# Expert weights in whole rows, 16 KB to a partition, and one turn of the activations per item

## The chip, the cores and the metric

One core of a Trainium2 chip runs the whole program. The metric is device time in microseconds for one execution, the median of the runs shown.

## The reference

The reference is one inference step of a two-layer trunk for 384 tokens (128 of context, 256 of a latent grid) of width 1024. Layer 0 mixes with attention and has a dense feed-forward part; layer 1 mixes with recurrent parts and ends in a mixture of eight experts, two per token:

```python
D_MODEL = 1024; N_EXPERTS = 8; TOP_K = 2; FF_EXPERT = 2048
# per token and chosen expert e, x of width 1024:
h = jax.nn.silu(x @ moe_w1[e]) * (x @ moe_w3[e])   # 1024 -> 2048
y = h @ moe_w2[e]                                  # 2048 -> 1024
```

All is computed in fp32. The change touches the experts only. Their weights are 8 MB for each of w1, w3 and w2 of one expert.

## The kernel before, in words

Tokens are routed first: each of the 384 tokens is written to two of the slots of a table in memory, 128 slots to an *item*. There is one item for each expert, and more for experts with over 128 tokens; this input has ten items in all. `item(w)` stands once for each engine (ScalarE L1002, TensorE L1422, VectorE L1977, GpSimd L629), unrolled for the eight experts and in a loop for the rest. The engines follow the order that is written out by hand in these functions and meet in semaphores.

The weights of an item come in twelve *panels* of 2 MB, 128 partitions by 4096 numbers (`e_source`, L352; `e_load`, issued by SyncE at L519). Panels 0 to 7 are w1 and w3: for g, the left or right half of the 2048 hidden columns, w1 in two panels and w3 in two, each 4 blocks of 128 rows by 1024 columns, so that a partition gets four pieces of 4 KB. Panels 8 to 11 are w2, in four pieces of 4 KB too. They go through a ring of four slots (three in `ring`, one in `arena`): panel j+4 is issued when TensorE has counted both halves of panel j in `half_used`.

A weight is not used as it lands. ScalarE writes the high part of each half panel, rounded to fp32r, to one of six buffers (`split_hi`, L993), VectorE overwrites the half with the rest (`split_lo`, L1967), and TensorE multiplies high by high, high by low and low by high (L1448): 24 matmuls of 128x128 by 128x512 a panel, 288 an item. ScalarE and VectorE are two panels ahead: at step j of their lists they split panel j+2.

The activations are handled between the splits. Rows of tokens are in `xg_tok`; TensorE turns them by eight transposes of 128x128 (`turn_xg`, L1405) after panel 10 of the item before, and ScalarE and VectorE split them into `xgh` and `xgl`. After panels 0 and 1 of a half g, ScalarE takes Silu of banks 0 and 1 (L1023); after panels 2 and 3 VectorE multiplies by banks 2 and 3 (L1992). In VectorE's list this product stands at step 3 (and 7), behind the split of panel 5 (and 9). TensorE turns the product (`turn_act`, L1418) after panel 4 for g = 0 and after panel 8 for g = 1, in eight transposes each; L1029 and L2000 split the result into `aeh` and `ael`. Panels 8 to 11 accumulate the answers in banks 6 and 7, ScalarE reads them out (L1010), and GpSimd stores them (L634) and loads the next item's rows (L632), one after the other, both by SWDGE.

```python
if j in (3, 7):                                   # VectorE, item(w), before
    g = j // 4
    dve.wait_ge(esilu_ready, w * 2 + (g + 1))
    dve.wait_ge(half_used, w * (2 * ITEM) + 2 * (j + 1))
```

Of the kernel before, what the change touches and what calls it, by code (L numbers as in the profile page):

```python
# [24 lines left out]
ALU = mybir.AluOpType  # L25
ACT = mybir.ActivationFunctionType
AX = mybir.AxisListType

P = 128
# [66 lines left out]
def trunk_step(nc, I, O):  # L96
    with ExitStack() as ctx:
# [133 lines left out]
        sil_e = jk[:, :, :].rearrange("p a b -> p (a b)")  # L231
# [183 lines left out]
        esilu_ready, eprod_ready = sem("esilu_ready"), sem("eprod_ready")  # L415
# [88 lines left out]
        def _(sp_):  # L504
# [10 lines left out]
            def e_load(w, e, j):  # L515
# [3 lines left out]
                sp_.dma_start(e_panel(j).rearrange("p (k n) -> p k n", k=4), e_source(e, j))\  # L519
# [133 lines left out]
        def _(act):  # L653
# [341 lines left out]
            def xg_hi(w):  # L995

                for b in range(2):
                    act.wait_ge(xg_turned, w * 2 + (b + 1))
                    act.activation(xgh[:, 4 * b:4 * b + 4, :], bank[4 + b][:, :].rearrange("p (k s) -> p k s", k=4),
                                   ACT.Copy).then_inc(xgh_ready, 1)  # L1000

            def item(w):  # L1002

                for j in range(ITEM):
                    if j == ITEM - 1:
# [3 lines left out]
                        for b in range(2):  # L1009
                            act.activation(og[:, 512 * b:512 * b + 512], bank[6 + b][:, :], ACT.Copy)\  # L1010
# [6 lines left out]
                    if j in (1, 5):  # L1017
                        g = j // 4
                        act.wait_ge(half_used, w * (2 * ITEM) + 8 * g + 4)
                        if not (isinstance(w, int) and w == 0 and g == 0):  # L1020
                            act.wait_ge(eprod_ready, w * 2 + g)
                        for b in range(2):
                            ins = act.activation(sil_e[:, 512 * b:512 * b + 512], bank[b][:, :], ACT.Silu)  # L1023
                        ins.then_inc(esilu_ready, 1)
                    if j in (4, 8):
                        g = (j - 4) // 4
                        for b in range(2):
                            act.wait_ge(act_turned, w * 4 + (2 * g + b + 1))
# [1025 lines left out]
```

## Time and profile before

| | us |
|---|---|
| median of 3 runs (1870.27, 1870.84, 1877.77) | 1870.84 |
| the profiled execution | 1869.45 |
| its span, first to last instruction | 1867.8 |
| the stage of the experts in it, from 1112 to 1830 | 718 |
| mean granted clock, share of full | 0.934 |

The profiled execution is 1.65 us longer than its span, which is what lies around the instructions. Its time lies 1.4 us below the median. Windows and timelines count microseconds from the span's start. PE is TensorE's matmuls and transposes, PEld its weight loads, DVE VectorE, ACT ScalarE, POOL GpSimd and SP SyncE.

### The profile page before, as it was taken

The numbers are of one execution on the slowest core, as the hardware profiler recorded it, in microseconds if no ns is written. First come the engines' busy times: TensorE is split into PE (matmuls) and PEld (weight loads), VectorE is DVE, ScalarE is ACT, GpSimd is POOL, SyncE is SP. The second block draws the span as 40 slices with busy tenths as digits, with TensorE's granted clock in tenths as the row PEclk, the third lists the DMA queues.
The fourth block names the chain that finished last, engine by engine and source line by source line (L and its number), as shares of the span: only waits on it lengthen the run. The fifth ranks groups of instructions, "written<-read, shape, count | busy, mean of one in ns | idle before, by whom it ended". The sixth has DMA issues, their size and how long they took to land.

```text
span 1867.8 us, 17205 instructions
## 1 busy us (share of the span) xinstructions
PE 1591.2 (85%) x6774; PEld 1145.1 (61%) x6774; DVE 964.7 (52%) x1160; ACT 771.2 (41%) x864; POOL 73.5 (4%) x122
## 2 busy tenths in 40 slices
PE   1399979896999999598986649999999999999991
PEld 0164535536999644454453438787877877877871
DVE  0111044423333000456853358778888888787885
ACT  0120034423222000334311247667667667776663
POOL 0411000000000000100000020000000000000001
PEclk9999999898999999799957869999999999999996
DMA  8724678821344223122200329999999999998993
GB/s 308 224 78 162 243 266 311 302 62 46 118 135 136 97 106 104 53 90 91 73 26 4 135 90 366 384 334 381 379 339 374 376 362 357 377 361 341 376 372 143
DMA packets 154779, 414.83 MB, mean 222 GB/s; under 512 B 12340, under 2 KB 39760, under 8 KB 154576
## 3 DMA queue, kind: packets, MB, share of 16 engines
q1 hardware_dynamic: 132640, 377.50, 54.6%
q0 software_dynamic: 7344, 27.79, 3.9%
q10 hardware_dynamic: 14720, 8.50, 1.7%
q8 instruction: 52, 0.85, 0.2%
q14 instruction: 23, 0.19, 0.0%
HBM read 391.74 MB, written 22.95 MB: 222 GB/s over the span
## 4 chain that ended last, share of the span: by engine, by line
PE 74%; DVE 9%; DMA 7%; ACT 4%; ACTq 3%; issue 2%; POOL 1%; DVEq 0%; POOLq 0%; SPq 0%
PE bank L1448 28%; PE bank L1265 10%; PE bank L1114 8%; PE bank L1277 6%; DMA ring<-in_moe_w_dram 5%; PE bank L1149 5%; PE bank L1117 4%; PE bank L1067 2%; DVE ring_parts L1967 2%; ACTq L683 2%; PE bank L1213 1%; PE bank L1418 1%; PE bank L1087 1%; PE bank L1243 1%; ACT ht_parts L993 1%
## 5 line engine op out<-in xcount | busy, mean ns | idle before, releaser
L1448 PE MATMUL bank<-arena_parts 128*128 128x512 f32 x1520 | 401.6, 392 | 0.7 <-DVE arena_parts L1974 0.6
L1967 DVE TENSOR_TENSOR ring_parts<-ring,arena_parts 128x2048 fp32r<-128x2048 f32 x124 | 278.4, 2287 | 95.9 <-ACT arena_parts L993 95.9
L1448 PEld LDWEIGHTS bank<-arena_parts 128*128 128x128 f32 x1520 | 284.8, 189 | 63.2 <-issue 3.1
L993 ACT ACTIVATE arena_parts<-ring 128x2048 fp32r<-128x2048 f32 x124 | 230.6, 1912 | 98.6 <-DMA ring<-in_moe_w_dram 94.2
L1448 PE MATMUL bank<-ring_parts,arena_parts 128*128 128x512 f32 x720 | 225.0, 394 | 0.0
L1114 PE MATMUL bank<-ht,ring 128*128 128x384 f32 x512 | 165.9, 486 | 0.0
L1448 PEld LDWEIGHTS bank<-ring_parts,arena_parts 128*128 128x128 f32 x720 | 137.1, 190 | 29.3
L1114 PEld LDWEIGHTS bank<-ht,ring 128*128 128x128 f32 x512 | 97.1, 190 | 67.1
L1265 PE MATMUL bank<-xn_parts,arena_parts 128*128 128x384 f32 x352 | 118.3, 336 | 4.4 <-DVE ht_parts L1665 4.4
L1265 PE MATMUL bank<-xn_parts,ring_parts 128*128 128x384 f32 x352 | 118.3, 336 | 0.0
L1265 PE MATMUL bank<-ht_parts,arena_parts 128*128 128x384 f32 x352 | 118.2, 336 | 0.0
L1277 PE MATMUL bank<-ring,arena 128*128 128x512 f32 x264 | 113.5, 592 | 0.7 <-issue 0.7
L1448 PE MATMUL bank<-ht_parts,arena_parts 128*128 128x512 f32 x320 | 97.0, 405 | 0.0
L1967 DVE TENSOR_TENSOR arena_parts<-arena,arena_parts 128x2048 fp32r<-128x2048 f32 x40 | 89.8, 2285 | 5.6 <-ACT arena_parts L993 5.6
L1448 PE MATMUL bank<-xn_parts,arena_parts 128*128 128x512 f32 x320 | 92.1, 389 | 0.0
L1277 PEld LDWEIGHTS bank<-ring,arena 128*128 128x128 f32 x264 | 50.1, 190 | 63.6 <-issue 63.6
L1527 DVE TENSOR_TENSOR ssum<-ss 128x3 f32<-128x3 f32 x4 | 0.7, 163 | 169.5 <-ACT xn L751 169.5
L993 ACT ACTIVATE arena_parts<-arena 128x2048 fp32r<-128x2048 f32 x40 | 74.6, 1910 | 22.9 <-DMA arena<-in_moe_w_dram 20.2
L1117 PE MATMUL bank<-ring,ht 128*128 128x512 f32 x192 | 83.0, 593 | 0.0
L1967 DVE TENSOR_TENSOR ring_parts<-ring,ht_parts 128x2048 fp32r<-128x2048 f32 x30 | 68.7, 2289 | 23.2 <-ACT ht_parts L993 23.2
L1671 DVE TENSOR_TENSOR arena<-arena,bank 128x384 f32<-128x384 f32 x22 | 12.2, 554 | 132.1 <-PE bank L1265 132.1
L751 ACT ACTIVATE xn<-bank 128x512 f32<-128x512 f32 x18 | 10.6, 599 | 164.3 <-PE bank L1277 117.9
(326 smaller groups left out, 2105.4 us busy)
## 6 DMA issues: line engine op xcount, KB each, us to landing
ring<-in_moe_w_dram SPq DMA_DIRECT2D x92, 2048.0 KB, 9.4
arena<-in_moe_w_dram SPq DMA_DIRECT2D x30, 2048.0 KB, 9.8
ring<-in_mod_w_dram SPq DMA_DIRECT2D x24, 2048.0 KB, 9.3
ring<-in_ff_w_dram SPq DMA_DIRECT2D x23, 1024.0 KB, 7.6
ring<-in_w_in_even_dram SPq DMA_DIRECT2D x6, 2048.0 KB, 9.8
ring<-in_w_in_odd_dram SPq DMA_DIRECT2D x6, 2048.0 KB, 7.8
ring<-in_ff_w_dram SPq DMA_DIRECT2D x5, 2048.0 KB, 7.8
routed<-arena POOLq DMA_DIRECT2D x1, 7168.0 KB, 20.8
```

The lines of the kernel that those rows point to most:

```text
L683: act.dma_start(shear[:, :, k_, :], bass.AP(tensor=I["b_rpb"].tensor, offset=(k_ + 4) * 31 + 15, ap=[[465, B_HEADS], [-1, GRID_W], [1, GRI ...
L993: act.activation(whi_moe[n_ % E_WHI], e_half(j, h), ACT.Copy).then_inc(whi_ready, 1)
L1067: ins = pe.matmul(bank[mod_bank(m)][q:q + 32, :], sc[:, k, :], w[:, k, :], start=(k < 4), stop=(k >= 4), skip_group_check=True)
L1087: ins = pe.transpose(bank[k % 4][:, P * t:P * t + P], xn[:, t, P * k:P * k + P], ident)
L1114: ins = pe.matmul(bank[i % 4][:, 0:T], w[:, k, n0:n0 + P], ht[:, k, :], start=(k == 0), stop=(k == KD - 1))
L1117: ins = pe.matmul(bank[i % 4][:, :], ht[:, k, P * t:P * t + P], w[:, k, :], start=(k == 0), stop=(k == KD - 1))
L1149: ins = pe.matmul(bank[2 * t + j][:, :], lhs, w[:, k, :], start=(k == 0), stop=(k == KD - 1))
L1213: pe.matmul(bank[j % 4][:, 0:k1 - k0], q_, k_, start=True, stop=True).then_inc(scores_done, 1)
L1265: ins = pe.matmul(bank[6 + g][:, 0:T], lhs[:, k % 4, c_], rhs[:, k, :], start=(k == 0 and lhs is wh and rhs is hth), stop=(k == KD - 1 and ...
L1277: ins = pe.matmul(bank[2 * t + n_][:, :], actt[:, f, P * t:P * t + P], w[:, f % 4, 512 * n_:512 * n_ + 512], start=(f == 0), stop=(f == KF ...
L1448: ins = pe.matmul(bank[base + b][:, :], lhs[:, c_, :], rhs[:, k, 512 * b:512 * b + 512], start=(first and h == 0 and k == 0 and n_ == 0), ...
L1967: dve.tensor_tensor(e_half(j, h, low=True), e_half(j, h), whi_moe[(2 * j + h) % E_WHI], ALU.subtract).then_inc(wlo_ready, 1)
```

## The change

The panels keep their size and number, and get another content. Panels 0 to 3 are w1 whole, panels 4 to 7 w3 whole, in order (j + 2) mod 4 of four blocks of 256 rows; a partition gets two adjacent rows of 2048, 16 KB in one piece. A panel of w2 gives a partition four adjacent rows of 1024, 16 KB too. Half h of a panel is one row of 2048 for w1 and w3, that is one contraction of 128 with four banks of 512. So w1 fills banks 0 to 3 and w3 banks 4 to 7. Because a partition holds adjacent rows, the transposes take every second number of `xg_tok` and every fourth of the hidden values.

Silu is taken once an item, of four banks, at ScalarE's step 4. Panel 7 is worked bank by bank: after each of its first three banks TensorE signals `w3_done`, VectorE multiplies in place (`product`), and TensorE turns the hidden values of a bank in four transposes (`turn_hidden`) one bank behind; the fourth is turned in the middle of panel 8. The products stand in VectorE's list at step 7, the first two behind the split of the first half of panel 9, the other two behind its second half. The answers go to banks 4 and 5, the rows of the next item to 6 and 7.

```diff
...
         a_tok = carve(D)
-        sil_e = jk[:, :, :].rearrange("p a b -> p (a b)")
+        hidden = [jk[:, 0, :], jk[:, 1, :], a_tok[:, 0:512], a_tok[:, 512:1024]]
         xg_tok = xn[:, 0, :]
...
             if j < UP:
-                g, m, kk = j // 4, (j % 4) // 2, j % 2
-                w_ = (I["moe_w1"], I["moe_w3"])[m][0, e].rearrange("o (k p) n -> p (o k) n", p=P)
-                return w_[:, 4 * kk:4 * kk + 4, D * g:D * g + D]
-            w_ = I["moe_w2"][0, e].rearrange("o (k p) n -> p (o k) n", p=P)
-            return w_[:, 4 * (j - UP):4 * (j - UP) + 4, :]
+                w_ = (I["moe_w1"], I["moe_w3"])[j // 4][0, e].rearrange("o (j p r) n -> p (o j) (r n)", p=P, r=2)
+                return w_[:, (j + 2) % 4:(j + 2) % 4 + 1, :]
+            w_ = I["moe_w2"][0, e].rearrange("o (j p r) n -> p (o j) (r n)", p=P, r=4)
+            return w_[:, j - UP:j - UP + 1, :]
...
                     sp_.wait_ge(half_used, w * (2 * ITEM) + 2 * (j - E_RING + 1))
-                sp_.dma_start(e_panel(j).rearrange("p (k n) -> p k n", k=4), e_source(e, j))\
+                sp_.dma_start(e_panel(j).unsqueeze(1), e_source(e, j))\
                    .then_inc(e_panel_in[j % E_RING], 16)
...
                     act.wait_ge(xg_turned, w * 2 + (b + 1))
-                    act.activation(xgh[:, 4 * b:4 * b + 4, :], bank[4 + b][:, :].rearrange("p (k s) -> p k s", k=4),
+                    act.activation(xgh[:, 4 * b:4 * b + 4, :], bank[6 + b][:, :].rearrange("p (k s) -> p k s", k=4),
                                    ACT.Copy).then_inc(xgh_ready, 1)
+
+            def hidden_hi(w, q):
+
+                act.wait_ge(act_turned, w * 4 + (q + 1))
+                act.activation(aeh[:, 4 * q:4 * q + 4, :], bank[q][:, :].rearrange("p (f s) -> p f s", f=4),
+                               ACT.Copy).then_inc(aeh_ready, 1)
...
                         for b in range(2):
-                            act.activation(og[:, 512 * b:512 * b + 512], bank[6 + b][:, :], ACT.Copy)\
+                            act.activation(og[:, 512 * b:512 * b + 512], bank[4 + b][:, :], ACT.Copy)\
                                .then_inc(og_ready, 1)
...
                             split_hi(w + 1, j + 2 - ITEM, h)
-                    if j in (1, 5):
-                        g = j // 4
-                        act.wait_ge(half_used, w * (2 * ITEM) + 8 * g + 4)
-                        if not (isinstance(w, int) and w == 0 and g == 0):
...
+                        if j == 8:
+                            hidden_hi(w, 2 + h)
+                    if j == 4:
+                        act.wait_ge(half_used, w * (2 * ITEM) + 8)
+                        if not isinstance(w, int) or w:
+                            act.wait_ge(act_turned, w * 4)
+                        for b in range(4):
+                            act.activation(hidden[b], bank[b][:, :], ACT.Silu).then_inc(esilu_ready, 1)
+                    if j == 7:
+                        hidden_hi(w, 0)
+                        hidden_hi(w, 1)
                     if j == 10:
...
                     pe.wait_ge(gb_kept, 8)
-                else:
-                    pe.wait_ge(ael_ready, w * 4)
+                xg = xg_tok.rearrange("p (j s r) -> p j r s", j=4, r=2)
                 for b in range(2):
-                    for k in range(4):
-                        ins = pe.transpose(bank[4 + b][:, P * k:P * k + P],
-                                           xg_tok[:, 512 * b + P * k:512 * b + P * k + P], ident)
+                    for k in range(4 * b, 4 * b + 4):
+                        ins = pe.transpose(bank[6 + b][:, P * (k % 4):P * (k % 4) + P], xg[:, (k // 2 + 2) % 4, k % 2, :], ident)
                     ins.then_inc(xg_turned, 1)
...
-            def turn_act(w, g):
-
-                pe.wait_ge(eprod_ready, w * 2 + (g + 1))
-                if g:
...
+            def turn_hidden(w, q):
+
+                pe.wait_ge(eprod_ready, w * 4 + (q + 1))
+                v = hidden[q].rearrange("p (s r) -> p r s", r=4)
+                for k in range(4):
+                    ins = pe.transpose(bank[q][:, P * k:P * k + P], v[:, k, :], ident)
+                ins.then_inc(act_turned, 1)
...
-                for j in range(ITEM):
-                    g, m, kk = j // 4, (j % 4) // 2, j % 2
-                    base = 6 if j >= UP else 2 * m
-                    first, last = (j == UP, j == ITEM - 1) if j >= UP else (kk == 0, kk == 1)
-                    if j == UP and not (isinstance(w, int) and w == 0):
+                def split_done(j, h):
+                    pe.wait_ge(wlo_ready, w * (2 * ITEM) + (KF + 2 * j + h + 1))
+
+                def up_mm(j, h, b, lhs, rhs, first, last):
+                    return pe.matmul(bank[4 * (j // 4) + b][:, :], lhs[:, 2 * (j % 4) + h, :],
+                                     rhs[:, 0, 512 * b:512 * b + 512],
+                                     start=(j % 4 == 0 and h == 0 and first), stop=(j % 4 == 3 and h == 1 and last))
+
+                for j in range(UP):
+                    if j == 0 and not (isinstance(w, int) and w == 0):
+                        pe.wait_ge(ael_ready, w * 4)
+                    if j == 4 and not (isinstance(w, int) and w == 0):
                         pe.wait_ge(og_ready, w * 2)
-                    elif first and m == 0 and not (isinstance(w, int) and w == 0 and g == 0):
-                        pe.wait_ge(esilu_ready, w * 2 + g)
-                    elif first and m == 1 and not (isinstance(w, int) and w == 0 and g == 0):
-                        pe.wait_ge(eprod_ready, w * 2 + g)
+                    if j == 0:
+                        pe.wait_ge(xgl_ready, w * 2 + 1)
+                    if j == 2:
+                        pe.wait_ge(xgl_ready, w * 2 + 2)
+                    if j < UP - 1:
+                        for h in range(2):
+                            split_done(j, h)
+                            wh, wl = e_parts(j, h, 1)
+                            for n_, (lhs, rhs) in enumerate(((xgh, wh), (xgh, wl), (xgl, wh))):
+                                for b in range(4):
+                                    ins = up_mm(j, h, b, lhs, rhs, n_ == 0, n_ == 2)
+                            ins.then_inc(half_used, 1)
+                        continue
                     for h in range(2):
-                        if j == 0:
-                            pe.wait_ge(xgl_ready, w * 2 + 1)
-                        elif j == 1:
-                            pe.wait_ge(xgl_ready, w * 2 + 2)
-                        elif j >= UP:
-                            pe.wait_ge(ael_ready, w * 4 + (j - UP + 1))
-                        pe.wait_ge(wlo_ready, w * (2 * ITEM) + (KF + 2 * j + h + 1))
+                        split_done(j, h)
+                    for b in range(4):
+                        for h in range(2):
+                            wh, wl = e_parts(j, h, 1)
+                            for n_, (lhs, rhs) in enumerate(((xgh, wh), (xgh, wl), (xgl, wh))):
+                                ins = up_mm(j, h, b, lhs, rhs, n_ == 0, n_ == 2)
+                            if b == 3:
+                                ins.then_inc(half_used, 1)
+                        if b < 3:
+                            ins.then_inc(w3_done, 1)
+                        if b:
+                            turn_hidden(w, b - 1)
+                for j in range(UP, ITEM):
+                    q = j - UP
+                    pe.wait_ge(ael_ready, w * 4 + (q + 1))
+                    for h in range(2):
+                        split_done(j, h)
                         wh, wl = e_parts(j, h, 2)
                         for k in range(2):
-                            c_ = 4 * (j - UP) + 2 * h + k if j >= UP else 4 * kk + 2 * h + k
-                            hi_, lo_ = (aeh, ael) if j >= UP else (xgh, xgl)
-                            for n_, (lhs, rhs) in enumerate(((hi_, wh), (hi_, wl), (lo_, wh))):
+                            c_ = 4 * q + 2 * h + k
+                            for n_, (lhs, rhs) in enumerate(((aeh, wh), (aeh, wl), (ael, wh))):
                                 for b in range(2):
-                                    ins = pe.matmul(bank[base + b][:, :], lhs[:, c_, :], rhs[:, k, 512 * b:512 * b + 512],
-                                                    start=(first and h == 0 and k == 0 and n_ == 0),
-                                                    stop=(last and h == 1 and k == 1 and n_ == 2))
+                                    ins = pe.matmul(bank[4 + b][:, :], lhs[:, c_, :], rhs[:, k, 512 * b:512 * b + 512],
+                                                    start=(c_ == 0 and n_ == 0), stop=(c_ == KE - 1 and n_ == 2))
                         ins.then_inc(half_used, 1)
-                    if j == 4 or j == 8:
-                        turn_act(w, (j - 4) // 4)
+                        if j == UP and h == 0:
+                            turn_hidden(w, 3)
                     if j == 10:
...
                     dve.wait_ge(xgh_ready, w * 2 + (b + 1))
-                    dve.tensor_tensor(xgl[:, 4 * b:4 * b + 4, :], bank[4 + b][:, :].rearrange("p (k s) -> p k s", k=4),
+                    dve.tensor_tensor(xgl[:, 4 * b:4 * b + 4, :], bank[6 + b][:, :].rearrange("p (k s) -> p k s", k=4),
                                       xgh[:, 4 * b:4 * b + 4, :], ALU.subtract).then_inc(xgl_ready, 1)
+
+            def product(w, q):
+
+                dve.wait_ge(esilu_ready, w * 4 + (q + 1))
+                if q < 3:
+                    dve.wait_ge(w3_done, w * 3 + (q + 1))
+                else:
+                    dve.wait_ge(half_used, w * (2 * ITEM) + 2 * UP)
+                dve.tensor_tensor(hidden[q], hidden[q], bank[4 + q][:, :], ALU.mult).then_inc(eprod_ready, 1)
+
+            def hidden_lo(w, q):
+
+                dve.wait_ge(aeh_ready, w * 4 + (q + 1))
+                dve.tensor_tensor(ael[:, 4 * q:4 * q + 4, :], bank[q][:, :].rearrange("p (f s) -> p f s", f=4),
+                                  aeh[:, 4 * q:4 * q + 4, :], ALU.subtract).then_inc(ael_ready, 1)
...
                             split_lo(w + 1, j + 2 - ITEM, h)
-                    if j in (3, 7):
-                        g = j // 4
-                        dve.wait_ge(esilu_ready, w * 2 + (g + 1))
-                        dve.wait_ge(half_used, w * (2 * ITEM) + 2 * (j + 1))
...
+                        if j == 7:
+                            if h == 0:
+                                product(w, 0)
+                                product(w, 1)
+                            else:
+                                hidden_lo(w, 0)
+                                product(w, 2)
+                                product(w, 3)
+                                hidden_lo(w, 1)
+                        if j == 8:
+                            hidden_lo(w, 2 + h)
                     if j == 10:
...
```

## Rows read from the trace of the kernel before

**Rows 1.** The page: busy time by engine; DMA share in 40 slices.

```profile
PE 1591.2 (85%) x6774; PEld 1145.1 (61%) x6774; DVE 964.7 (52%) x1160; ACT 771.2 (41%) x864; POOL 73.5 (4%) x122
...
DMA  8724678821344223122200329999999999998993
```

**Rows 2.** Busy time in windows that are the second and third item.

```profile
core 0: us, PE busy (x) PEld busy (x) DVE busy (x) ACT busy (x) POOL busy (x), PEclk, DMA share, GB/s
...
1183.00:1255.50 72.50, 70.02 (x313) 57.73 (x312) 59.46 (x34) 50.43 (x37) 1.07 (x2) 0.98 0.94 360
1255.50:1326.40 70.90, 68.41 (x313) 56.36 (x312) 59.37 (x34) 50.50 (x36) 1.07 (x2) 1.00 0.97 372
```

**Rows 3.** Waits of TensorE, 1184 to 1831 us.

```profile
PE bank L1418 <- DVE arena L1992: 22.3, 9, 3.2
```

**Rows 4.** Timeline of TensorE at the turns: start, us, [idle before].

```profile
1141.95 1.03 PE L1418 MATMUL bank<-cst,arena 128*128 128x128 f32 x8
...
1212.81 1.89 PE L1418 MATMUL bank<-cst,arena 128*128 128x128 f32 x8 [2.48 <-DVE arena L1992]
...
1429.43 1.09 PE L1418 MATMUL bank<-cst,arena 128*128 128x128 f32 x8 [2.74 <-DVE arena L1992]
...
1452.18 1.04 PE L1418 MATMUL bank<-cst,arena 128*128 128x128 f32 x8
1452.97 0.71 PE L1448 MATMUL bank<-arena_parts 128*128 128x512 f32 x2
```

**Rows 5.** Chain of waits, 1193 to 1220 us: start, us, what.

```profile
1194.04 11.06 DMA ring<-in_moe_w_dram
...
1209.28 2.28 DVE ring_parts L1967
1211.56 1.21 DVE arena L1992 x2
```

**Rows 6.** Transfers of L519: issues at 1436.04, 1410.0, 1426.7; the whole stage.

```profile
1436.04 5.81 SPq L519 DMA_DIRECT2D ring<-in_moe_w_dram  x2
...
DMA to landing us min/median/max: 7.8/7.8/7.8
...
L519 SPq DMA_DIRECT2D ring<-in_moe_w_dram x1: 368/368/368, 1410.0 to 1410.0; - x1
...
DMA to landing us min/median/max: 11.7/11.7/11.7
...
L519 SPq DMA_DIRECT2D ring<-in_moe_w_dram x1: 368/368/368, 1426.7 to 1426.7; - x1
...
DMA to landing us min/median/max: 10.2/10.2/10.2
...
DMA to landing us min/median/max: 7.5/9.6/12.3
```

**Rows 7.** The Silu passes: duration ns min/median/max.

```profile
L1023 ACT ACTIVATE jk<-bank x40: 571/594/603, 1125.8 to 1795.5; 128x512 f32<-128x512 f32 x40
```

**Rows 8.** Timeline of ScalarE and VectorE when panel 9 lands.

```profile
1443.87 3.72 ACT L993 ACTIVATE arena_parts<-ring 128x2048 fp32r<-128x2048 f32 x2 [3.12 <-DMA ring<-in_moe_w_dram]
...
1445.82 4.49 DVE L1967 TENSOR_TENSOR ring_parts<-ring,arena_parts 128x2048 fp32r<-128x2048 f32 x2 [2.04 <-ACT arena_parts L993]
1450.23 1.28 DVE L1992 TENSOR_TENSOR arena<-jk,bank 128x512 f32<-128x512 f32 x2
```

**Rows 9.** Windows with a full queue (2, 4 KB pieces); SP's queue.

```profile
306.00:336.00 30.00, 30.00 (x216) 16.94 (x209) 11.77 (x59) 14.24 (x40) 0.00 (x0) 1.00 1.05 386
1407.00:1431.00 24.00, 21.13 (x97) 17.06 (x96) 20.03 (x11) 16.48 (x13) 0.53 (x1) 1.00 1.03 412
...
q1 hardware_dynamic: 132640, 377.50, 54.6%
```

**Rows 10.** DMA issues of GpSimd: count, KB each, median us to landing.

```profile
xn<-routed POOLq DMA_DIRECT2D x11, 512.0 KB, 6.9
answered<-ht POOLq DMA_DIRECT2D x10, 512.0 KB, 8.0
```

More of the change, by code:

```diff
@@ L414, in trunk_step @@
         act_turned, aeh_ready, ael_ready = sem("act_turned"), sem("aeh_ready"), sem("ael_ready")
-        esilu_ready, eprod_ready = sem("esilu_ready"), sem("eprod_ready")
+        w3_done, esilu_ready, eprod_ready = sem("w3_done"), sem("esilu_ready"), sem("eprod_ready")
         og_ready, yacc_ready = sem("og_ready"), sem("yacc_ready")
@@ L1016, in item @@
                             split_hi(w + 1, j + 2 - ITEM, h)
-                    if j in (1, 5):
-                        g = j // 4
-                        act.wait_ge(half_used, w * (2 * ITEM) + 8 * g + 4)
-                        if not (isinstance(w, int) and w == 0 and g == 0):
[L1021 to L1028, printed above, removed]
-                            act.activation(aeh[:, 8 * g + 4 * b:8 * g + 4 * b + 4, :],
-                                           bank[4 + b][:, :].rearrange("p (f s) -> p f s", f=4), ACT.Copy)\
-                               .then_inc(aeh_ready, 1)
+                        if j == 8:
[9 more added lines that the diff above has]
+                        hidden_hi(w, 1)
                     if j == 10:
@@ L1407, in turn_xg @@
                     ins.then_inc(xg_turned, 1)
-            def turn_act(w, g):
-                pe.wait_ge(eprod_ready, w * 2 + (g + 1))
-                if g:
-                    pe.wait_ge(ael_ready, w * 4 + 2 * g)
-                else:
-                    pe.wait_ge(xgl_ready, w * 2 + 2)
-                for b in range(2):
-                    for k in range(4):
-                        ins = pe.transpose(bank[4 + b][:, P * k:P * k + P],
-                                           a_tok[:, 512 * b + P * k:512 * b + P * k + P], ident)
-                    ins.then_inc(act_turned, 1)
@@ L1984, in item @@
                             split_lo(w + 1, j + 2 - ITEM, h)
-                    if j in (3, 7):
-                        g = j // 4
-                        dve.wait_ge(esilu_ready, w * 2 + (g + 1))
-                        dve.wait_ge(half_used, w * (2 * ITEM) + 2 * (j + 1))
-                        if not (isinstance(w, int) and w == 0 and g == 0):
-                            dve.wait_ge(act_turned, w * 4 + 2 * g)
-                        for b in range(2):
-                            ins = dve.tensor_tensor(a_tok[:, 512 * b:512 * b + 512], sil_e[:, 512 * b:512 * b + 512],
-                                                    bank[2 + b][:, :], ALU.mult)
-                        ins.then_inc(eprod_ready, 1)
-                    if j in (4, 8):
-                        g = (j - 4) // 4
-                        for b in range(2):
-                            dve.wait_ge(aeh_ready, w * 4 + (2 * g + b + 1))
-                            c_ = slice(8 * g + 4 * b, 8 * g + 4 * b + 4)
-                            dve.tensor_tensor(ael[:, c_, :], bank[4 + b][:, :].rearrange("p (f s) -> p f s", f=4),
-                                              aeh[:, c_, :], ALU.subtract).then_inc(ael_ready, 1)
+                        if j == 7:
[9 more added lines that the diff above has]
+                            hidden_lo(w, 2 + h)
                     if j == 10:
```

1 line of the change is left out of this document (removed).

## The prediction

> **What bounds the kernel now.** The page comes first. TensorE is busy 85% of the span and ScalarE and VectorE 41 and 52%; from slice 25 on, where the experts run, the DMA share stands at 0.9 [rows 1]. Two resources are near their limits there, so busy shares don't say which one sets the time. I cut the stage into its ten items, each from one read-out of the answers to the next; two of them show the pattern [rows 2]. The one at clock 1.00 has TensorE busy 68.41 of 70.90 us: 68.4 us is the work of an item, and the other 2.49 us are waiting. The one at a mean clock of 0.98 takes 72.50 and is busy 70.02, 1.6 us more for the same 313 instructions, because the granted clock fell to its half level (1.2 of 2.4 GHz) just after the stall.
>
> The waits of TensorE between 1184 and 1831 us have a single entry: 22.3 us in nine times, the transposes of the activations (L1418) waiting for VectorE's product (L1992) [rows 3]. It is the first of an item's two turns, after panel 4; the second, after panel 8, never waits. Its rows [rows 4] show idle times of 2.48 and 2.74 us and the two prices of what follows: 1.09 us for eight transposes at the full clock, 1.89 after a fall (so in four of the nine). In the first item (1141.95) there is no wait.
>
> The chain of waits says why [rows 5]: TensorE frees a slot of the ring, the next panel is 11.06 us under way, ScalarE makes its high part, VectorE its low part, and only then comes the product, since VectorE's list puts the product of panels 0 to 3 behind the split of panel 5. So a product costs a *landing* where it stands behind the split of a panel that is still in the air. This is the loop to follow through the change: panel j+4 is asked for when panel j is done, at 5.44 us a panel (one is asked for at 1436.04; the issue of the next, 0.37 us long, ends 5.81 later) [rows 6].
>
> **The edit, part by part.**
>
> *Work of TensorE.* 288 matmuls and 24 transposes an item, before and after; the order over banks changes, and every matmul has its own weight load in both. Nothing: 68.4 us stay.
>
> *Two Silu passes of two become one of four; four products, four high and four low parts, as before.* The same instructions of 128x512 in the same number, a Silu 594 ns [rows 7], a product 0.6 to 0.7 us (two in 1.28) [rows 8]. ScalarE's block of four, 2.4 us, stands after the split of panel 6, three panels before it is wanted; it is hidden by ScalarE's 20 us of idle time an item [rows 2].
>
> *The first turn goes.* Its idle time goes with it, and the falls of the clock behind it: 22.3 us, and 1.6 us in four of nine items.
>
> *The one turn that is left.* VectorE now does split(9,0), product 0, product 1, split(9,1), low part 0, product 2, product 3. TensorE turns product 0 after two of the four banks of panel 7. Let T be the end of panel 5, when panel 9 is asked for. TensorE reaches the turn after one panel and half of another: T + 5.44 + 2.72 = T + 8.16. Product 0 is ready after the landing, nothing to ScalarE's start, 1.95 us until VectorE starts, 2.2 us of split, 0.65 of product and some 0.1 for the hand-overs. In the item at 1398.9 panel 9 was asked for at 1436.04, landed after 7.8, ScalarE started at 1443.87, VectorE at 1445.82, two splits until 1450.23 [rows 6, 8]. Together: T + landing + 5.0. The stall is landing − 3.2.
>
> *The landing of panel 9.* The 7.8 us above were reached only because the old stall had let the queue run dry. Earlier in the same item panel 5 took 11.7 us and panel 8, three later, 10.2: the queue that the answers and the next rows leave behind shrinks by 0.5 us a panel [rows 6]. The new pieces of 16 KB shorten a transfer. Where the queue is full, 2 KB pieces move 386 GB/s and 4 KB pieces 412 [rows 9]: a panel of 2.097 MB takes 5.43 and 5.09 us, so 512 pieces fewer gave 0.34 us, and 384 fewer again should give 0.26 by the same price for one. So panel 5 starts from 11.7 − 0.26, and the queue shrinks by 0.76 us a panel over four panels: 8.4 us for panel 9. The bounds are 7.2 (the shortest of the stage, 7.5, less 0.26) and 10.2 (no better than panel 8 now). The stall is 5.2 us, from 4.0 to 7.0.
>
> The Trainium skill (DMA: Bandwidth & Descriptors, Specifications) puts line rate at 512 B a piece and above; by that rule 16 KB would give nothing over 4 KB, and the sum would be 2.6 us higher. Rows 9 speak against it, since 4 KB beats 2 KB by 6%.
>
> *Behind the stall.* Product 2 waits for split(9,1). Counted from the turn: 0.6 product 1, 2.2 split, 0.65 low part, 0.65 product = 4.1 us, while TensorE has 3.5 us of work (0.4, 1.36, 0.4, 1.36): a second stall of 0.5 us at the full clock and about none at half. A wait of 2.5 us brought the clock down in four cases of nine; one of 5 us should do it each time, for 1.6 us (the loss of one fall) up to 3.2 (two). I take 2.0 for clock and second stall together. Panels 8 to 11 find their splits ready: the next slot, panel 11's, is freed 4 to 6 us after the turn and wanted 22 us after it.
>
> *The queues of SP and GpSimd.* SP issues the same twelve transfers an item. GpSimd's two transfers (8.0 us the answers, 7.0 the next rows) [rows 10] have 128 rows, 8 for each of 16 engines. If each row now waits for a 16 KB piece (an eighth of 4.83 us) instead of a 4 KB one, each transfer is 3.6 us longer. The rows would be there some 24 us into an item and are wanted after panel 10, past 60 us: nothing.
>
> *The sum.* An item was 68.4 + 2.5 + 0.7 = 71.6 us and becomes 68.4 + 5.2 + 2.0 = 75.6: 4.0 us more, in nine items 36 us. The first item had no stall and pays 7.2. That is 43 us on the profiled execution's 1869.45 us, **1913 us**. It lies 1.4 us under the median of the runs, 1870.84, which is less than I can resolve.
>
> **Rivals.**
>
> *A. Not slower: the transfers gain so much that the turn hardly waits.* The mechanism is the landing of panel 9 in one place. An item is as long as now if stall, second stall and clock come to 3.2 us; with no fall that is a landing near 5.9 us. For it speaks that the panels are now 2 MB in one run in memory, which no row shows. Against it: the shortest landing of 118 is 7.5 us [rows 6], of which 5.1 is moving the bytes. It gives 1870 us; below that it would be faster. 7%.
>
> *B. The short end:* the queue is dry by panel 9, landing 7.2, stall 4.0, the clock falls now and then (1.0 with the second stall). Item 73.4; 9 × 1.8 + 5.0 = 21 us: 1891. For it: DMA has more idle time behind a longer stall. 15%.
>
> *C. The transposes get dearer.* They read every fourth number of a row of 512. Eight transposes now cost 0.79 us (1452.18 to 1452.97) [rows 4], from adjacent numbers. If reading 16 B apart doubles them, 16 transposes an item add 1.6 us, 16 in all: 1929. The Trainium skill (SBUF — State Buffer, Door 1: The DMA port swizzle) says that each access to a new 16-byte line pays a penalty, and four fp32 fill a line, so it speaks for this. No row of this trace has such a transpose, so its bounds are none and double; I take none, because its nearest rows, the transposes of rows 4, are of the same size and engine and differ in the step alone. 14%.
>
> *D. The queue doesn't shrink,* landing 10.2, the fall costs two steps: stall 7.0, item 78.6, 9 × 7.0 + 10.2 = 73 us: 1943. For it: two panels are always under way, and no row shows the queue under pieces of 16 KB. 8%.
>
> *E. The next rows land late.* By the sum above they have 36 us to spare; 1%.
>
> **How the numbers follow.** The forecast holds 55%, from 1900 to 1925. The range must reach B and C and most of D: 1888 to 1940. A difference of 0.5%, 9.4 us, is about what a measurement of this kernel can tell from none. Below 1861 lies 2%, the far end of A; within it 5%; above it 93%.
>
> **What would show it.** In the profile after, the waits of TensorE name the first transposes of the hidden values behind VectorE's product, ten times, 4 to 6 us each; the old wait after panel 4 is gone. The item at steady state is 74 to 77 us and has a stretch at the half clock behind that wait. SP's queue has 122 × 384 = 46,800 packets fewer than its 132,640 [rows 9], and full stretches move more than 412 GB/s. Rival C shows in transposes above 273 ns. The prediction is wrong if TensorE reaches the turn later than VectorE's product, or if the panel that the product stands behind has landed in 6 us.

## The result, and the profile after

The changed kernel takes 1925.93 us (median of four executions, 1924.02 to 1927.65), the kernel before 1870.59 beside it: a ratio of 1.0286, with a 95% interval of 1.0259 to 1.0313. The profiled execution took 1927.18 us, its span 1925.6. That is 58 us more span, where 43 had been forecast.

The page after: busy time, the DMA share and SP's queue.

```profile
PE 1608.8 (84%) x6774; PEld 1157.2 (60%) x6774; DVE 969.2 (50%) x1160; ACT 772.1 (40%) x864; POOL 73.5 (4%) x122
...
DMA  8715589621443232222102277897987978979883
...
q1 hardware_dynamic: 85792, 377.50, 52.2%
```

TensorE is as busy as before, and the DMA row has sevens and eights where it had nines [rows 1]. SP's queue has 85,792 packets for the same 377.50 MB, 46,848 fewer [rows 9]: the pieces are 16 KB each, as meant.

Windows of two items after and the sum over the ten, to be read beside [rows 2].

```profile
1192.20:1269.50 77.30, 71.31 (x314) 58.47 (x313) 59.87 (x34) 50.59 (x37) 1.07 (x2) 0.96 0.87 340
...
1347.80:1424.30 76.50, 70.27 (x313) 57.75 (x313) 59.87 (x34) 50.60 (x37) 1.07 (x2) 0.98 0.88 343
...
sum 774.95, PE 712.11 PEld 583.41 DVE 595.53 ACT 503.18 POOL 9.98; mean PE 71.21 PEld 58.34 DVE 59.55 ACT 50.32 POOL 1.00
```

The same sum of the kernel before, over its ten items from 1112.15 to 1830 us, in one row of windows cut in the same way:

```profile
sum 717.85, PE 694.74 PEld 572.03 DVE 591.47 ACT 502.39 POOL 9.91; mean PE 69.47 PEld 57.20 DVE 59.15 ACT 50.24 POOL 0.99
```

The stage went from 717.9 to 775.0 us, 57 us, which is nearly the whole loss. TensorE's busy time grew by 17.4 us and its idle time from 23.1 to 62.8, by 39.7. The waits say where (engine, line, who ended the wait, us, times, longest):

```profile
PE bank L1413 <- DVE jk L2002: 48.9, 10, 5.8
PE bank L1422 <- DVE arena_parts L1985: 13.3, 10, 2.1
```

The one wait of [rows 3], at the turn after panel 4, is gone. At its place stand two. L1413 is `turn_hidden` behind the product (L2002), ten times 4.9 us. L1422 are the matmuls of w1 and w3 behind VectorE's split (L1985), ten times 1.3 us, which had not been forecast as a wait. TensorE's timeline in the item at 1192 shows their order:

```profile
1229.32 1.07 PE L1422 MATMUL bank<-arena_parts 128*128 128x512 f32 x4
1231.92 2.98 PE L1422 MATMUL bank<-arena_parts 128*128 128x512 f32 x12 [1.54 <-DVE arena_parts L1985]
1239.36 1.13 PE L1413 MATMUL bank<-cst,jk 128*128 128x128 f32 x4 [4.45 <-DVE jk L2002]
1240.13 2.91 PE L1422 MATMUL bank<-arena_parts 128*128 128x512 f32 x6
```

Panel 6 ends at 1230.38; panel 7 wants both halves at once for its bank-by-bank order, and waits 1.54 us; two banks, then 4.45 us for product 0. The transposes and matmuls behind it run at the half clock: four transposes take 1.13 us, six matmuls 2.91, against 0.63 and 1.65 at the full clock in the first experiment below. The chain of waits up to there:

```profile
1224.97 9.47 DMA ring<-in_moe_w_dram
...
1234.47 1.92 ACT arena_parts L992
...
1236.41 0.04 DVE ring_parts L1985
...
1238.62 0.69 DVE jk L2002
...
1239.36 1.13 PE bank L1413 x4
```

Panel 9 is asked for at 1224.97 and 9.47 us under way; ScalarE's high part, VectorE's low part and the product follow, and TensorE resumes at 1239.36. The window from the turn on shows the clock at half and the transfers at rest (DMA share 0):

```profile
1239.30:1243.50 4.20, 4.14 (x14) 3.46 (x15) 3.75 (x4) 0.60 (x1) 0.00 (x0) 0.50 0.00 0
```

From the end of panel 5 to the turn that is 14.4 us: landing + 4.9, the sum of the prediction (landing + 5.0) with another landing in it. The landings of panels 5 and 9 in this item (issued at 1203.2 and 1225.0), and of all in the stage:

```profile
DMA to landing us min/median/max: 11.3/11.3/11.3
...
DMA to landing us min/median/max: 9.5/9.5/9.5
```

```profile
DMA to landing us min/median/max: 7.9/9.8/12.1
```

Two windows with a full queue, and GpSimd's two transfers:

```profile
1207.00:1213.00 6.00, 6.00 (x29) 4.95 (x28) 5.19 (x4) 3.85 (x3) 0.03 (x1) 1.00 1.02 432
1214.00:1232.00 18.00, 16.46 (x74) 13.34 (x72) 14.86 (x8) 15.41 (x12) 0.00 (x0) 1.00 1.05 430
```

```profile
xn<-routed POOLq DMA_DIRECT2D x11, 512.0 KB, 10.2
answered<-ht POOLq DMA_DIRECT2D x10, 512.0 KB, 12.5
```

A full queue moves 430 GB/s with 16 KB pieces; the prediction's 4.83 us a panel are 434. Yet the shortest landing of the stage is 7.9 us and not 7.2, and the median 9.8, against 7.5 and 9.6 in [rows 6]. The answers take 12.5 us in place of 8.0, the next rows 10.2 in place of 6.9 [rows 10].

### The profile page after: what moved, and what is told of

It is laid out like the page before. It is cut to its first block, busy times and chain, and to the rows that moved or that the text cites. A ratio compares the mean times of both kernels' runs of the same rounds, so it can differ in the third digit from the quotient of the medians.

```text
span 1925.6 us, 17119 instructions
## 1 busy us (share of the span) xinstructions
PE 1608.8 (84%) x6774; PEld 1157.2 (60%) x6774; DVE 969.2 (50%) x1160; ACT 772.1 (40%) x864; POOL 73.5 (4%) x122
## 3 DMA queue, kind: packets, MB, share of 16 engines
q1 hardware_dynamic: 85792, 377.50, 52.2%
## 4 chain that ended last, share of the span: by engine, by line
PE 76%; DVE 7%; DMA 7%; ACT 4%; ACTq 3%; issue 2%; POOL 1%; DVEq 0%; POOLq 0%
PE bank L1422 19%; PE bank L1467 11%; PE bank L1266 10%; PE bank L1115 8%; PE bank L1278 6%; DMA ring<-in_moe_w_dram 5%; PE bank L1150 4%; PE bank L1118 4%; PE bank L1068 2%; ACTq L682 2%; PE bank L1413 1%; PE bank L1214 1%; ACT arena_parts L992 1%; PE bank L1088 1%; PE bank L1244 1%
## 5 line engine op out<-in xcount | busy, mean ns | idle before, releaser
L1985 DVE TENSOR_TENSOR ring_parts<-ring,arena_parts 128x2048 fp32r<-128x2048 f32 x124 | 280.2, 2288 | 92.1 <-ACT arena_parts L992 92.1
L1422 PE MATMUL bank<-arena_parts 128*128 128x512 f32 x1120 | 297.9, 410 | 13.9 <-DVE arena_parts L1985 13.3
L1422 PEld LDWEIGHTS bank<-arena_parts 128*128 128x128 f32 x1120 | 218.7, 199 | 66.1 <-DVE arena_parts L1985 17.7
L1422 PE MATMUL bank<-ring_parts,arena_parts 128*128 128x512 f32 x480 | 129.2, 391 | 0.0
L1467 PE MATMUL bank<-arena_parts 128*128 128x512 f32 x400 | 112.1, 390 | 0.0
L1422 PEld LDWEIGHTS bank<-ring_parts,arena_parts 128*128 128x128 f32 x480 | 90.7, 189 | 19.2
L1985 DVE TENSOR_TENSOR arena_parts<-arena,arena_parts 128x2048 fp32r<-128x2048 f32 x40 | 90.0, 2289 | 22.1 <-ACT arena_parts L992 22.0
L1467 PEld LDWEIGHTS bank<-arena_parts 128*128 128x128 f32 x400 | 75.1, 188 | 15.7
L1689 DVE TENSOR_TENSOR arena<-arena,bank 128x384 f32<-128x384 f32 x22 | 12.2, 554 | 132.1 <-PE bank L1266 132.1
L1985 DVE TENSOR_TENSOR ring_parts<-ring,ht_parts 128x2048 fp32r<-128x2048 f32 x30 | 68.6, 2288 | 14.2 <-ACT ht_parts L992 14.2
## 6 DMA issues: line engine op xcount, KB each, us to landing
ring<-in_mod_w_dram SPq DMA_DIRECT2D x24, 2048.0 KB, 10.1
ring<-in_w_in_even_dram SPq DMA_DIRECT2D x6, 2048.0 KB, 10.2
```

The source lines that it names most:

```text
L1422: return pe.matmul(bank[4 * (j // 4) + b][:, :], lhs[:, 2 * (j % 4) + h, :], rhs[:, 0, 512 * b:512 * b + 512], start=(j % 4 == 0 and h == ...
L1467: ins = pe.matmul(bank[4 + b][:, :], lhs[:, c_, :], rhs[:, k, 512 * b:512 * b + 512], start=(c_ == 0 and n_ == 0), stop=(c_ == KE - 1 and ...
L1985: dve.tensor_tensor(e_half(j, h, low=True), e_half(j, h), whi_moe[(2 * j + h) % E_WHI], ALU.subtract).then_inc(wlo_ready, 1)
```

## The experiments

In the first four the question is whether the time lies in the order of VectorE's list (theory O) or in the pieces and the transposes (theory P).

**Products ahead of the landing.** The kernel after, with VectorE's and ScalarE's lists changed:

```diff
-                        if j == 7:
+                        if j == 6:
                             if h == 0:
                                 product(w, 0)
                                 product(w, 1)
                             else:
-                                hidden_lo(w, 0)
                                 product(w, 2)
+                                hidden_lo(w, 0)
                                 product(w, 3)
                                 hidden_lo(w, 1)
...
-                    if j == 7:
+                    if j == 6:
                         hidden_hi(w, 0)
                         hidden_hi(w, 1)
```

> The kernel after with one thing moved: the four products and the first two low parts stand around the split of panel 8 in VectorE's list, ahead of panel 9, and ScalarE's first two high parts ahead of its split of panel 9. Theory O (the order: the product queued behind the landing of panel 9): the wait of the first turn, 48.9 us in ten, falls to 5 to 15 us, the falls of the clock behind it mostly go (TensorE busy in the stage 712 us, down to 688 to 696), the wait at the start of panel 7 stays at 13 us or grows a little; the time is 1860 to 1872 us. Theory P (the 16 KB pieces and the transposes that read 16 B apart cost the time): the order changes under 15 us, the time stays above 1910 us.

Measured: 1859.90 us, 0.9922 of the kernel before (0.9896 to 0.9948). The one wait that is left of the two, the start of the turn in the item at 1190, and a whole item:

```profile
PE bank L1422 <- DVE arena_parts L1985: 11.9, 10, 2.0
```

```profile
1232.49 0.63 PE L1413 MATMUL bank<-cst,jk 128*128 128x128 f32 x4
1232.88 1.65 PE L1422 MATMUL bank<-arena_parts 128*128 128x512 f32 x6
```

```profile
1331.30:1400.80 69.50, 69.11 (x314) 56.83 (x313) 59.56 (x34) 50.23 (x36) 1.06 (x2) 1.00 0.96 376
```

The wait at the turn is gone from the list altogether, the one at panel 7 stays at 11.9 us, and the granted clock is 1.00 through an item. Some 66 us went with the place of a few entries in two lists. This is theory O; theory P wanted over 1910. An item at full clock is busy 69.11 us, 0.7 more than the 68.41 of [rows 2]: the work had been put down as unchanged.

**Small pieces.** The kernel after, with the 16 KB pieces undone (8 KB for w1 and w3, 4 KB for w2) and with them the transposes from a step of four numbers (those of `xg_tok` likewise):

```diff
-                w_ = (I["moe_w1"], I["moe_w3"])[j // 4][0, e].rearrange("o (j p r) n -> p (o j) (r n)", p=P, r=2)
-                return w_[:, (j + 2) % 4:(j + 2) % 4 + 1, :]
-            w_ = I["moe_w2"][0, e].rearrange("o (j p r) n -> p (o j) (r n)", p=P, r=4)
-            return w_[:, j - UP:j - UP + 1, :]
+                w_ = (I["moe_w1"], I["moe_w3"])[j // 4][0, e].rearrange("o (k p) n -> p (o k) n", p=P)
+                return w_[:, 2 * ((j + 2) % 4):2 * ((j + 2) % 4) + 2, :]
+            w_ = I["moe_w2"][0, e].rearrange("o (k p) n -> p (o k) n", p=P)
+            return w_[:, 4 * (j - UP):4 * (j - UP) + 4, :]
...
-                v = hidden[q].rearrange("p (s r) -> p r s", r=4)
+                v = hidden[q].rearrange("p (r s) -> p r s", r=4)
```

> The kernel after with its pieces undone: w1 and w3 come in two pieces of 8 KB to a partition, w2 in four of 4 KB, and the transposes read adjacent numbers; bank order and the single turn stay. Theory O: the wait of the turn stays at 4 to 6 us an item, the time within 10 us of 1926. Theory P: the time falls below 1895 us. On the landings: if the longer unqueued landing of the kernel after (8.3 to 8.7 us against 7.8 before) comes from the size of the pieces, it falls back to 7.8 to 8.2 here, and full stretches move 412 to 420 GB/s in place of 425 to 432.

Measured: 1922.57 us, ratio 1.0258 (1.0218 to 1.0297); the interval overlaps that of the kernel after, so the pieces are worth less than this can tell.

```profile
PE bank L1413 <- DVE jk L2002: 52.6, 10, 6.0
...
PE bank L1422 <- DVE arena_parts L1985: 5.3, 8, 1.0
```

```profile
DMA to landing us min/median/max: 7.4/9.2/11.1
```

```profile
1214.00:1232.00 18.00, 17.44 (x78) 14.17 (x77) 15.09 (x7) 14.99 (x12) 0.00 (x0) 1.00 1.01 410
1285.00:1303.00 18.00, 18.00 (x81) 14.93 (x80) 13.77 (x8) 14.98 (x12) 0.00 (x0) 1.00 1.01 420
```

The two waits together are 57.9 us in place of 62.2, so 4 us of waits go with the pieces. The landings are 7.4 at the shortest and 9.2 at the median, and a full queue moves 410 to 420 GB/s. So with pieces of 16 KB a full queue is faster and a panel lands later, the shortest by 0.5 us and the median by 0.6. Nearly the whole loss stays without them: theory P is out.

**The kernel before with w2 in 16 KB pieces,** 4 of 12 panels.

```diff
-            w_ = I["moe_w2"][0, e].rearrange("o (k p) n -> p (o k) n", p=P)
-            return w_[:, 4 * (j - UP):4 * (j - UP) + 4, :]
+            w_ = I["moe_w2"][0, e].rearrange("o (j p r) n -> p (o j) (r n)", p=P, r=4)
+            return w_[:, j - UP:j - UP + 1, :]
...
-                                           a_tok[:, 512 * b + P * k:512 * b + P * k + P], ident)
+                                           a_tok[:, 512 * b:512 * b + 512].rearrange("p (s r) -> p r s", r=4)[:, k, :], ident)
```

> The kernel before with only its w2 panels (4 of 12) in pieces of 16 KB, and its 16 transposes of the hidden values an item reading 16 B apart; order and turns as before. Theory O: 1871 us within 5. Theory P: a third of the loss of 55 us or more, 1885 us and above. The transposes of L1418: the strided read costs TensorE nothing if eight of them still end 0.79 us after they began; double would be 16 us in all.

Measured: 1879.78 us, ratio 1.0028 (1.0007 to 1.0050). The kernel before took 1874.34 us beside it, so the edit costs 5.4 us. The time is 4 us over the 1871 within 5 that were expected, and the loss is well under a third of 55. The wait at the turn, and the weight loads and transposes of L1418:

```profile
PE bank L1418 <- DVE arena L1992: 24.5, 10, 3.5
```

```profile
L1418 PEld LDWEIGHTS bank<-cst,arena x160: 195/212/231, 1142.9 to 1819.1; 128*128 128x128 f32 x160
L1418 PE MATMUL bank<-cst,arena x160: 270/284/489, 1143.2 to 1819.2; 128*128 128x128 f32 x160
```

```profile
1238.50 1.23 PE L1418 MATMUL bank<-cst,arena 128*128 128x128 f32 x8
```

Eight transposes take 1.23 us where they took 1.04 [rows 4]. In the kernels here with adjacent transposes the load is 137 to 141 ns (median), so reading 16 B apart costs a weight load about 70 ns and eight transposes 0.2 us: neither none, as was taken, nor double. In ten items that is 4 us, and the wait at the turn is 2.2 us longer than in [rows 3]; together they cover the 5.4.

**The kernel before with its product ahead of the landing.**

```diff
-                    if j in (3, 7):
+                    if j in (2, 6):
                         g = j // 4
                         dve.wait_ge(esilu_ready, w * 2 + (g + 1))
-                        dve.wait_ge(half_used, w * (2 * ITEM) + 2 * (j + 1))
+                        dve.wait_ge(half_used, w * (2 * ITEM) + 2 * (j + 2))
```

> The kernel before with only its product moved ahead of the splits of panels 5 and 9 in VectorE's list. Theory O: the 22.3 us of waits at L1418 go, and most of the 6 us that the clock loses; 1842 to 1850 us. Rival Q (the transfers are the bound once the stall is gone, since only the stall let the queue run dry): landings pass 12.2 us and TensorE waits for VectorE's splits at L1448 instead; 1858 us or more.

Measured: 1840.14 us (1839.95 to 1842.04), ratio 0.9819 (0.9782 to 0.9856).

```profile
1184.30:1252.50 68.20, 68.20 (x313) 56.50 (x312) 59.56 (x34) 50.34 (x37) 1.06 (x2) 1.00 1.00 385
1252.50:1320.70 68.20, 68.20 (x313) 56.50 (x312) 59.37 (x34) 50.34 (x36) 1.07 (x2) 1.00 1.00 384
```

```profile
DMA to landing us min/median/max: 7.6/10.2/12.2
```

TensorE is busy in every microsecond of an item, 68.20 of 68.20. The transfers carry it with a share of 1.00 and a longest landing of 12.2 us, so rival Q fails, if only just. This is the fastest kernel of the study, and it needs no new layout.

**The Silu block a step earlier** in ScalarE's list.

```diff
-                    if j == 4:
+                    if j == 3:
                         act.wait_ge(half_used, w * (2 * ITEM) + 8)
```

In the kernel after the block ends at 1225.3 in the item at 1192, and panel 7 had landed at 1224.7.

> The kernel after with ScalarE's block of four Silu one step earlier (behind its split of panel 5, not of panel 6). In the kernel after the block ends 0.6 us after panel 7 has landed. If the block's place is what makes TensorE wait for both halves at the start of panel 7 (13.3 us in ten), about 0.6 us an item goes: 5 to 8 us of that wait are left, and 4 to 8 us of time. If the wait comes only from the landing and the two halves, it stays at 12 to 14 us. The wait of the turn stays at 4 to 6 us an item in both.

Measured: 1929.26 us, ratio 1.0297 (1.0259 to 1.0335), no faster than the kernel after.

```profile
PE bank L1413 <- DVE jk L2002: 53.9, 10, 6.4
...
PE bank L1422 <- DVE arena_parts L1985: 7.4, 8, 1.4
PE bank L1422 <- DVE ring_parts L1985: 0.6, 1, 0.6
```

The wait at panel 7 fell as expected, from 13.3 to 8.0 us, and the one at the turn rose from 48.9 to 53.9. Their sum, 61.9, is what it was (62.2). The expectation on the time was wrong for that reason: both waits lie between the end of panel 5 and the turn, and the end of that stretch is set by the landing of panel 9. A wait inside it only shows part of the loss earlier.

**All of it: products ahead, Silu earlier, panel 7 begun with its first half.**

`bank_mm(b, h)` is the three matmuls of half h into bank b.

```diff
...
+                    split_done(j, 0)
+                    bank_mm(0, 0)
+                    bank_mm(1, 0)
+                    split_done(j, 1)
                     for b in range(4):
-                        for h in range(2):
+                        for h in range(1 if b < 2 else 0, 2):
...
```

> The first experiment (products ahead of panel 9), the Silu block a step earlier, and panel 7 begun with the first half alone: banks 0 and 1 take their three matmuls of the first half before TensorE waits for the second. If the three waits found so far are all that the change costs, all are under 3 us together and the time is that of the kernel before with its product ahead, 1840 us, to 1848. If something else of the change costs time (more clock falls, slower matmul order, pieces), it stays above 1850.

Measured: 1854.88 us (1853.93 to 1857.47), ratio 0.9905 (0.9869 to 0.9941), short of the 1840 to 1848 expected.

```profile
PE bank L1413 <- DVE jk L2010: 10.3, 10, 1.6
```

```profile
1325.40:1395.20 69.80, 68.75 (x313) 56.78 (x313) 59.65 (x34) 50.37 (x36) 1.06 (x2) 1.00 0.96 375
```

```profile
1213.26 9.16 DMA ring<-in_moe_w_dram
...
1222.44 1.93 ACT ht_parts L992
...
1224.40 1.81 DVE ring_parts L1993
...
1226.61 0.69 DVE jk L2010
```

The wait at panel 7 is gone, and 1 us an item is left at the turn: the product now stands behind the first half of panel 8, and the chain is the old one with another panel in it. Against the kernel before with its product ahead, an item has 0.55 us more of busy time and 1.0 us of wait, in ten items 15 us; 14.7 lie between the medians (taken on two chips).

**The same with small pieces.**

> The previous kernel with its pieces undone (8 KB and 4 KB, adjacent transposes). If the pieces matter by their rate (430 against 412 GB/s) once the stall no longer gives the transfers idle time, this is slower by 5 us or more; if the landing of a panel is what counts, which small pieces shorten by some 0.5 us, it is equal or a little faster, within 4 us of the previous one.

Measured: 1851.53 us (1849.65 to 1854.46) on the same chip as the previous kernel's 1854.88 (1853.93 to 1857.47); ratio 0.9888 (0.9852 to 0.9924).

```profile
L1413 PEld LDWEIGHTS bank<-cst,jk x80: 137/140/144, 1157.8 to 1784.4; 128*128 128x128 f32 x80
```

```profile
1324.00:1393.70 69.70, 68.53 (x314) 56.33 (x313) 59.55 (x34) 50.47 (x36) 1.06 (x2) 1.00 0.96 377
```

As in the second experiment, small pieces are ahead by 3 us, here and there within the spread of the runs. The higher rate of a full queue gains nothing even here, where only 1 us of stall an item is left. Adjacent transposes bring the weight load back to 140 ns and 0.2 us of busy time an item.

**The product one half panel later** in VectorE's list of the kernel after: behind the second half of panel 9.

```diff
-                        if j == 7:
-                            if h == 0:
-                                product(w, 0)
-                                product(w, 1)
-                            else:
-                                hidden_lo(w, 0)
+                        if j == 7 and h == 1:
+                            product(w, 0)
+                            product(w, 1)
+                            hidden_lo(w, 0)
...
```

> The kernel after with its first two products behind both halves of panel 9 instead of the first. The theory of the order gives the price of one more half split, 2.2 us, to each item's turn: the wait grows from 4.9 to about 7 us, the time by 20 to 24 us, or 25 to 30 if the longer wait costs more of the clock. If the turn waited for something else than VectorE's list (the landing of panel 9 by itself, a bank), nothing changes.

Measured: 1953.45 us in the median of three executions, ratio 1.0410 (1.0359 to 1.0461), 27.5 us more than the kernel after. A fourth execution took 4232.86 us, which no trace explains; it is neither in the ratio nor in this median. The wait, and the first and last matmuls of w1 and w3 here and in the kernel after:

```profile
PE bank L1413 <- DVE jk L2002: 70.8, 10, 8.4
...
L1422 PE MATMUL bank<-arena_parts x1120: 387/389/792, 1118.7 to 1892.1; 128*128 128x512 f32 x187
...
L1422 PE MATMUL bank<-arena_parts x1120: 387/389/795, 1113.0 to 1863.1; 128*128 128x512 f32 x187
```

The wait grew by 21.9 us, 2.2 an item, the half split that was put before it. From the first to the last of these matmuls it is 773.4 us against 750.1: 23.3 more, of which the turn has 21.9 and the wait at panel 7 the rest (15.0 us against 13.3). The clock costs nothing further: over nine items TensorE is busy 638.6 us here and 639.2 there. In this execution the stage also begins 5.7 us later, behind work that the edit does not touch, and that is the rest of the 29 us between the two profiled executions (1956.45 and 1927.18).

## Why the prediction was right, and by how much it missed

**The bound now, and the first turn.** Right. The product behind a landing is what stalls TensorE: moving it alone makes the kernel before 1.8% faster (1.4 to 2.2), 34 us, where 22 us of waits and 6 of clock had been named, 28 in all or 1.5%.

**The one turn that is left.** Right in mechanism: T + landing + 5.0 was forecast, 14.4 us with a landing of 9.5 were found, and the price of a half split (2.2 us) came out in the last experiment. What was not seen is that panel 7 waits for both halves at its start. It costs nothing of its own, as the earlier Silu showed, but it means that the stall, forecast as one of 5.2 us, appears as two, 1.3 and 4.9, 6.2 together.

**The landing of panel 9** was the term that was mis-sized: 8.4 us forecast, 9.7 found in the mean of the ten items (9.4 to 10.1). The step that failed is "the queue shrinks by 0.76 us a panel". Over the nine items behind the first, panel 5 lands after 10.9 us and panel 9 after 9.7, so that it shrinks by 0.30. Both parts of the 0.76 were too large. Its 0.5 had been read from the one item in which panel 5 takes longest (11.7 us); over the same nine items of the kernel before, panel 5 takes 11.0 us and panel 8 10.0, which is 0.35 a panel. Its 0.26, the gain of larger pieces, does not show: with small pieces in the same order (the second experiment) the queue shrinks by 0.26 a panel, and panel 9 lands after 9.2 us, 0.5 earlier. The start of the count, 11.4 us for panel 5, was 0.5 too high and hid as much of the error.

Of the 1.3 us that the landing is longer, 1.0 reaches the stall, 6.2 us an item in place of 5.2, which is 10 us of the sum. The rest is met by the other terms: in the item at 1192 TensorE's own work up to the turn takes 8.4 us (14.4 less 6.0 of waits) and not 8.16, and what follows the landing 4.9 and not 5.0.

The Trainium skill's rule that line rate is reached from 512 B on (DMA: Bandwidth & Descriptors, Specifications), set aside in the prediction for [rows 9], gave the better time: with its 2.6 us the sum is 1916. On the rate itself the measurement decides, 430 GB/s over 412.

**Work of TensorE: nothing** was wrong by 0.7 us an item, 7 us in all (69.1 us at the full clock in the first experiment). The 69.11 us fall to 68.75 in the kernel that begins panel 7 with its first half, to 68.53 with adjacent transposes, and the kernel before has 68.41. So 0.36 us go with the start of panel 7 (the earlier Silu is in the same step), 0.22 with the transposes that read apart, and 0.12 are left to the order of banks and the transposes by fours, which no run separates.

**Behind the stall.** 2.0 us for clock and second stall were taken. An item after is busy 71.0 us ((712.11 − 72.90) / 9, the ten less the first), 1.9 over the 69.1 of the full clock: right. The waits name no second stall.

**The sum.** 69.1 + 6.2 + 1.9 = 77.2 us an item against 75.6, and 77.3 is what nine items show ((774.95 − 79.25) / 9). The item before had been put at 71.6 and is 71.9 in the mean ((717.85 − 70.85) / 9). So each of nine items grew by 5.4 us and not 4.0, and the first by 8.4 and not 7.2. That is 14 us more in the profiled execution, and the forecast of 1913 lay 13 us under the measured 1926: inside the range, and 1 us beyond the 1900 to 1925 that had been given to the forecast itself. Of the signs named, the ten waits of 4 to 6 us, the stretch at the half clock, the packets and the rate came; an item of 74 to 77 us did not, as the nine are 76.5 to 78.3 us long, six of them over 77.

**The queues of SP and GpSimd.** Right: 3.6 us more for each of GpSimd's transfers were forecast, 4.5 and 3.3 found, and TensorE does not wait for them. The Trainium skill (DMA: Bandwidth & Descriptors, Queues, rings and completion order) says that an engine goes round its queues by packets; the traces are in line with it, since the store takes 12.5 us beside pieces of 16 KB and 8.2 beside small ones in the same order (the second experiment), the next rows 10.2 and 7.7.

**The rivals.** A needed a landing near 5.9 us; the shortest was 7.9. B's landing of 7.2 never came. C was true in a quarter: its sign came (284 ns for a transpose, over 273), but eight transposes take 0.2 us more, not 0.8. Its 1929 us lies nearest to the measured time, which is coincidence. The 16-byte lines of the Trainium skill (SBUF — State Buffer, Door 1: The DMA port swizzle) point at the place, the weight load at 204 to 212 ns against 140, but the price is 2 to 4 us in ten items, not 16. Nor do the lines account for all: numbers 8 B apart, two to a line, cost as much (209 ns). D, a queue that doesn't shrink, lay nearer in its mechanism than the forecast: 10.2 us of landing against 8.4, with 9.7 found. Its waits of 7.0 us an item were 6.2 in the mean, and its fall of the clock 1.9 and not 3.2. E played no part.

## What to carry to other kernels

Before an operation is put into an in-order list, ask what stands ahead of it there and when *that* can start: here 66 us of 1926 hung on a product that stood behind the split of a panel still in the air. A layout that moves bytes faster helps only where a full queue is the bound; where one transfer's landing is in the loop, look at the landing. And two stalls inside one loop are one loss: removing the first makes the second longer.

## What the runs showed of the hardware

- Pieces of 16 KB move a full queue at 430 GB/s where 4 and 8 KB move 410 to 420, but a 2 MB panel lands 0.5 us later (shortest 7.9 against 7.4 us, median 9.8 against 9.2; with the product ahead, 7.9 against 7.5 and 10.0 against 9.4). Why is open: no view shows how the last pieces of a panel are spread over the engines.
- A weight load for a transpose takes 140 ns from adjacent fp32 numbers and 204 to 212 ns from numbers 16 B apart. From numbers 8 B apart it is no cheaper, as the transposes of the token rows show in the kernel after:

```profile
L1405 PEld LDWEIGHTS bank<-cst,xn x88: 195/209/231, 1110.5 to 1881.4; 128*128 128x128 f32 x88
```

- GpSimd's transfers of 512 KB, a store and a load, take 12.5 and 10.2 us when SP's pieces are 16 KB, and 8.2 and 7.7 in the same kernel with small pieces.
